# Three heads in one pass of the DeltaNet branch, with row lengths summed by ScalarE

**Profiler page.** How to read it: one execution, slowest core, us unless ns; L and a number is a source line. 1 busy time by engine, 2 the same in 40 slices (tenths; PEclk the granted TensorE clock), 3 DMA queues, 4 the chain that set the end, 5 groups by cost and what they waited for, 6 DMA issues and landing times.

```text
span 2386.0 us, 33268 instructions
## 1 busy us (share of the span) xinstructions
PE 2143.3 (90%) x13117; PEld 1662.5 (70%) x13117; DVE 1625.1 (68%) x1757; ACT 1166.4 (49%) x1086; POOL 180.1 (8%) x222
## 2 busy tenths in 40 slices
PE   6988988898879989986889999999999999999980
PEld 4666656665655668865668887787787787787770
DVE  2454445454564553325788988988988989888874
ACT  2332223222222342213467777777777777777761
POOL 1010011001100000000010000110110101001002
PEclk8988988898879999996999999999999999999995
DMA  4111011100111123333589999999999999999974
GB/s 109 37 36 36 3 36 36 37 19 10 28 27 27 37 57 93 97 128 132 205 322 375 380 373 373 367 380 370 373 382 371 372 375 369 378 371 362 374 274 186
DMA packets 164501, 495.98 MB, mean 208 GB/s; under 512 B 11896, under 2 KB 85752, under 8 KB 131608
## 3 DMA queue, kind: packets, MB, share of 16 engines
q1 hardware_dynamic: 152887, 452.72, 52.2%
q0 software_dynamic: 6912, 25.17, 2.8%
q10 hardware_dynamic: 4608, 16.78, 1.7%
HBM read 473.66 MB, written 20.97 MB: 207 GB/s over the span
## 4 chain that ended last, share of the span: by engine, by line
PE 43%; DVE 25%; DMA 18%; issue 7%; ACT 6%; DVEq 0%; SPq 0%; POOL 0%; POOLq 0%; ACTq 0%
PE ps L632 42%; DVE w L1845 15%; DMA arena<-in_w_gate_up_dram 11%; DMA arena<-in_w_down_dram 5%; ACT w L1363 4%; DVE xgT L1937 1%; DVE xs L2052 1%; DVE arena L1924 1%; DVE arena L1955 1%; PE ps L934 1%; DVE actT L1941 1%; DVE arena L1633 0%; DVE arena L1713 0%; DVE arena L1709 0%; DVE arena L1965 0%
## 5 line engine op out<-in xcount | busy, mean ns | idle before, releaser
L1845 DVE TENSOR_TENSOR w<-arena,w 128x2048 fp32r<-128x2048 f32 x384 | 869.0, 2284 | 132.4 <-ACT w L1363 131.3
L1363 ACT ACTIVATE w<-arena 128x2048 fp32r<-128x2048 f32 x384 | 733.7, 1916 | 333.4 <-DMA arena<-in_w_gate_up_dram 211.3
L632 PE MATMUL ps<-w,xgT 128*128 128x512 f32 x3072 | 722.9, 394 | 0.8 <-DVE w L1845 0.7
L632 PEld LDWEIGHTS ps<-w,xgT 128*128 128x128 f32 x3072 | 573.6, 189 | 138.5 <-issue 17.0
L632 PE MATMUL ps<-arena 64*64 64x64 f32 (+4 forms) x6048 | 628.8, 280 | 26.0 <-DVE arena L1644 7.7
L632 PEld LDWEIGHTS ps<-arena 64*64 64x64 f32 (+3 forms) x6048 | 435.2, 158 | 197.7 <-issue 150.1
L632 PE MATMUL ps<-w,actT 128*128 128x512 f32 x1536 | 366.4, 396 | 25.8 <-DVE w L1845 11.0
L632 PEld LDWEIGHTS ps<-w,actT 128*128 128x128 f32 x1536 | 287.8, 190 | 92.4 <-DVE w L1845 18.5
L573 POOL TENSOR_TENSOR waited<-ones 128x1 f32<-128x1 f32 x65 | 48.3, 742 | 1487.3 <-PE ps L1035 1013.3
L1629 DVE TENSOR_TENSOR arena<-arena,ps 128x256 f32<-128x256 f32 x64 | 26.9, 421 | 106.3 <-PE ps L632 106.3
L1783 DVE TENSOR_TENSOR cols_lo<-arena,cols_hi 128x1024 fp32r<-128x1024 f32 (+1 forms) x32 | 34.7, 1092 | 79.4 <-ACT cols_hi L1312 79.4
(11 more groups left out here) (275 smaller groups left out, 1964.6 us busy)
## 6 DMA issues: line engine op xcount, KB each, us to landing
arena<-in_w_gate_up_dram SPq DMA_DIRECT2D x256, 1024.0 KB, 6.9
arena<-in_w_down_dram SPq DMA_DIRECT2D x128, 1024.0 KB, 7.0
arena<-in_w_in_dram SPq DMA_DIRECT2D x60, 512.0 KB, 5.3
expert_rows<-arena ACTq DMA_DIRECT2D x32, 512.0 KB, 8.3
arena<-in_w_branch_b_dram SPq DMA_DIRECT2D x8, 512.0 KB, 6.1
arena<-in_w_out_dram SPq DMA_DIRECT2D x2, 2048.0 KB, 7.6
xs<-in_x_dram SPq DMA_DIRECT2D x4, 512.0 KB, 5.4
arena<-in_w_branch_a_dram SPq DMA_DIRECT2D x8, 256.0 KB, 5.5
```

The costliest lines, as they stand in the source:

```text
L632: return nc.tensor.matmul(o, lhsT, rhs, start=start, stop=stop, **kw)
L1363: A(w_hl[b][0], w_raw[b], ACT.Copy).then_inc(s(f"hi_ready{b}"), 1)
L1845: V.tensor_tensor(w_hl[b][1], w_raw[b], w_hl[b][0].bitcast(F32), ALU.subtract)\
```

**Old kernel.**

| What | Value |
|---|---|
| median of 3 runs | 2394.05 us (2387.87 to 2407.21) |
| the profiled execution | 2387.77 us, span 2386.0 us |
| TensorE busy | 2143.3 us (90%) |
| VectorE busy | 1625.1 us (68%) |
| ScalarE busy | 1166.4 us (49%) |
| mean granted TensorE clock | 0.934 |

**Reference program.**

```python
qkv = silu(centred_depthwise_conv(qkv, conv_w))       # 5 taps
q, k, v = split(qkv)
q = l2_normalize(q) * B_HEAD_DIM ** -0.5              # x * rsqrt(sum(x*x) + EPS), per token and head
k = l2_normalize(k)
# per direction, chunked: (I + strict(beta k k^T * decay))^-1 on the right-hand side, then a scan
v_new = u_i - w_i @ state
o_i = q_dec @ state + qk @ v_new
state = state * g_last + k_dec^T @ v_new
o = rms_norm(o_f + o_b, norm_w) * silu(z)
```

**Patch.** The work of a pass now belongs to three heads: the projection and convolution of head h+1, the matrices and the inverse of head h, and the scan of head h-1 (its result is scaled and transposed one pass later still). `head` on each engine interleaves them, and a `last_scan` follows the eighth pass. Buffers that two heads share are doubled, and the attention's buffers are placed elsewhere. Both directions of a round are handled together: ScalarE and VectorE take 128x512 and no longer 128x256. Projections are issued in halves of four k tiles, the z projection in four tiles, and z goes from PSUM through silu without a copy. The sums of squares are made by ScalarE from the transposed q and k with `accum_out`, 128x128 at a time, so q is now transposed as well.

On TensorE (cut; `ahead_part` is half a projection of head h+1):

```diff
-                for w in range(2):
-                    for t in range(TT):
-                        last = mm(bank(1)[:, w * TT + t:w * TT + t + 1], tile(sq[:, w, :], t), ones[:, 0:1])
-                last.then_inc(s("ss_ps"), 1)
...
-                scan(0)
-                scan(1)
-                if nxt:
-                    proj_z(hn, bn)
...
-                scan(2)
-                scan(3)
...
-                pe.wait_ge(s("tail"), 8 * h + 8)
-                for t in range(TT):
-                    last = nc.tensor.transpose(tiles_of(6)[:, t, :], yb[:, t, :], ident[:, :])
-                last.then_inc(s("ybT_ps"), 1)
-                if nxt:
-                    pe.wait_ge(s("ybT_ready"), h + 1)
+            def keys_by_token(h):
+                pe.wait_ge(s("silu_qkv"), h + 1)
+                if h:
+                    pe.wait_ge(s("cross_ready"), h)
+                for t in range(TT):
+                    last = nc.tensor.transpose(tiles_of(5)[:, t, :], tile(qkv[h % 2][:, 1, :], t), ident[:, :])
+                last.then_inc(s("k_tok_ps"), 1)
...
+            def head(h):
+                g = h - 1
...
+                keys_by_token(h)
+                queries_by_token(h)
+                key_products(h)
+                if h:
+                    solved(g, 0)
+                ahead_part(0, 0)
+                if h:
+                    out_and_state(g, 0)
+                ahead_part(0, 1)
+                if h:
+                    from_state(g, 1)
+                values_by_token(h)
+                first_powers(h)
+                if h:
+                    solved(g, 1)
+                ahead_part(1, 0)
+                squares(h, 1)
+                if h:
+                    out_and_state(g, 1)
+                ahead_part(1, 1)
+                if h >= 2:
+                    result_to_features(h - 2, 0)
+                grow(h, 1)
+                squares(h, 2)
+                if h:
+                    from_state(g, 2)
+                ahead_part(2, 0)
...
+                cross_inputs(h)
+                if h:
+                    out_and_state(g, 3)
+                proj_z(h, 3)
+                if nxt:
+                    decays(h + 1, BWD)
+                cross_blocks(h)
```

On ScalarE:

```diff
-                A(sq, qkv[b][:, 0:2, :], ACT.Square).then_inc(s("sq_ready"), 1)
+            def square_sums(w, bk):
+                for t in range(TT):
+                    last = A(sq[:, w, t * P:(t + 1) * P], tiles_of(bk)[:, t, :], ACT.Square,
+                             accum_out=sums[:, w, t:t + 1])
+                last.then_inc(s("sq_sums"), 1)
...
+                se.wait_ge(s("k_tok_ps"), h + 1)
+                square_sums(1, 5)
+                A(k_tok[h % 2], tiles_of(5), ACT.Copy).then_inc(s("k_tok_ready"), 1)
+                se.wait_ge(s("q_tok_ps"), h + 1)
+                square_sums(0, 1)
+                se.wait_ge(s("scalars_ready"), 8 * h + 1)
+                A(rt[:, :, :], ss[:, :, :], ACT.Sqrt).then_inc(s("rt_ready"), 1)
```

On VectorE the pass now reads (cut at both ends of the rounds):

```diff
+                key_scalars(h)
+                if h:
+                    new_values(g, 0)
+                    state_and_out(g, 0)
+                key_matrices(h)
+                values_and_query_scale(h)
...
+                add_power(h, 5)
+                if h:
+                    state_and_out(g, 3)
+                cross_in(h)
+                if h:
+                    sum_of_directions(g)
+                cross_out(h)
```

More of the change, by code:

```diff
@@ L159, in build @@
         junk = work.take(D)
[L162 to L176, removed]
@@ L192, in build @@
[L192 to L197, removed]
+        deltanet = Area(MIXER_FLOATS, WORK_FLOATS + 4096)
+        raw = deltanet.take(3, S + 2 * HALO)
+        cv = deltanet.take(3, S)
+        sq = deltanet.take(2, S)
+        LAST_HEAD_FREE = deltanet.at
+        qkv = [deltanet.take(3, S) for _ in range(2)]
+        sz = [deltanet.take(S) for _ in range(2)]
@@ new lines, in build @@
+        k_tok = [deltanet.take(TT, P) for _ in range(2)]
+        v_r = [deltanet.take(TT, P) for _ in range(2)]
+        qkd = [deltanet.take(2, TT, P) for _ in range(2)]
+        tT = [deltanet.take(2, TT, P) for _ in range(2)]
+        gmask = deltanet.take(2, TT, P)
+        decay = gmask
+        d_strict = deltanet.take(2, TT, P)
+        d_incl = deltanet.take(2, TT, P)
+        pw = deltanet.take(2, TT, P)
+        pwT = deltanet.take(2, TT, P)
+        pw_c = deltanet.take(2, TT, HB)
+        pwT_c = deltanet.take(2, TT, HB)
@@ L217, in build @@
         sc = [work.take(S) for _ in range(2)]
[L218 to L221, removed]
+        pr = [work.take(S) for _ in range(2)]
+        qa, ka, va = [yaT[:, 1, :]], [yaT[:, 2, :]], [split(yaT[:, 3, :], (TT, P))]
+        for _ in range(2):
+            qa.append(work.take(S))
+            ka.append(work.take(S))
+            va.append(work.take(TT, P))
+        PAIR_BUFFER = (0, 1, 2, 1)
         prT = [work.take(TT, P) for _ in range(2)]
@@ L435, in load_merge @@
                               (wa_v, PAIRS, n * P), (wb_v, KD, n * P)])
[L437 to L442, removed]
+            for h in range(BH):
+                if h >= 2:
+                    sp.wait_ge(s("proj_qkv"), 3 * (h - 1))
+                load_head(h, h % 2)
+                if h >= 2:
+                    sp.wait_ge(s("proj_z"), h - 1)
+                load_z(h, h % 2)
             for p in range(PAIRS):
                 if p < 2:
-                    sp.wait_ge(s("proj_z"), BH - 1 + p)
+                    sp.wait_ge(s("proj_qkv"), 3 * (BH - 1 + p))
                 else:
@@ L560, in _ @@
             pool.memset(raw[:, :, HALO + S:], 0.0).then_inc(s("pool_setup"), 1)
[L561 to L567, removed]
+            for b in range(2):
+                pool.memset(tT[b], 0.0).then_inc(s("tT_cleared"), 1)
+            pool.wait_ge(s("gates_dve"), 10)
+            gate_masks(0)
+            for h in range(BH):
+                masks(h)
+                if h < BH - 1:
+                    gate_masks(h + 1)
+            pool.wait_ge(s("silu_qkv"), BH)
+            pool.wait_ge(s("sq_sums"), 2 * BH)
             pool.iota(t_i, [[1, DW]], base=-(TT - 1) * P, channel_multiplier=-1).then_inc(s("pool_setup"), 1)
@@ new lines, in proj_qkv, with proj_z @@
+                for k in range(4 * half, 4 * half + 4):
+                    last = mm(bank(part % 2), wcols[b][:, part, k, :], hT[:, k, :], k == 0, k == KD - 1)
+                if half:
+                    last.then_inc(s("proj_qkv"), 1)
+            def proj_z(h, t):
+                b = h % 2
+                if t == 0:
+                    pe.wait_ge(s(f"zcols_loaded{b}"), 16 * (h // 2 + 1))
+                    if h < BH - 1:
+                        pe.wait_ge(s("raw_ready"), 3 * h + 5)
@@ L672, in proj_qkv @@
                     else:
-                        pe.wait_ge(s("raw_ready"), 3 * h + 1)
+                        pe.wait_ge(s("qkva_ready"), 2)
                 for k in range(KD):
[L675 to L680, removed]
-                for t in range(TT):
[L682 to L685, removed]
+                    last = mm(tiles_of(1)[:, t, :], hT[:, k, t * P:(t + 1) * P], wcols[b][:, 3, k, :],
+                              k == 0, k == KD - 1)
@@ L687, in pair_k @@
+                if t == TT - 1:
+                    last.then_inc(s("proj_z"), 1)
             def pair_k(p, part, k):
@@ new lines, in first_powers, with squares, block @@
+            def first_powers(h):
+                pe.wait_ge(s("pT_made"), 2 * h + 2)
+                pe.wait_ge(s("qkd_ready"), 2 * h + 2)
+                for d in (FWD, BWD):
+                    for t in range(TT):
+                        last = nc.tensor.transpose(tiles_of(6 + d)[:, t, :], pwT[:, d, t, :], ident[:, :])
+                    last.then_inc(s("pw0_ps"), 1)
+            def squares(h, n):
+                def block(a, a_c, d, t, rows):
+                    return a[rows, d, t, rows] if n == 1 else a_c[rows, d, t, :]
+                if n == 1:
+                    pe.wait_ge(s("pw0_ready"), 2 * h + 2)
+                    pe.wait_ge(s("scalars_ready"), 8 * h + 6)
+                else:
+                    pe.wait_ge(s("pw_ready"), LEVELS * h + n - 1)
+                    pe.wait_ge(s("pwT_ready"), (LEVELS - 1) * h + n - 1)
@@ L785, in head @@
                 for d in (FWD, BWD):
[L786 to L789, removed]
-                        pe.wait_ge(s("scalars_ready"), 9 * h + 7)
-                    for t in range(TT):
-                        last = nc.tensor.transpose(tiles_of(2 + d)[:, t, :], pwT[:, d, t, :], ident[:, :])
-                    last.then_inc(s(f"pw_ps{d}"), 1)
-                def squares(d, n):
-                    def block(a, a_c, t, rows):
-                        return a[rows, d, t, rows] if n == 1 else a_c[rows, d, t, :]
-                    pe.wait_ge(s(f"pw_ready{d}"), h * (LEVELS + 1) + n)
-                    if n > 1:
-                        pe.wait_ge(s(f"pwT_ready{d}"), h * (LEVELS - 1) + n - 1)
```

(216 more changed lines are left out.)

617 lines of the change are left out of this document (295 added, 322 removed).

**Estimate beforehand.** TensorE was taken to bound the DeltaNet heads: 8 x 61 - 6 + 30 = 512 us against 630 us, saving 118 us, taken as 110 us. That gave 2284 us, range 2248 to 2332 us.

**Outcome.** New time over old: 0.9483, so faster.

The changed kernel takes 2270.59 us (median of 4 runs, 2268.81 to 2274.67) against 2392.22 us before (4 runs): 0.9483 of the time, 95% interval 0.944 to 0.9527, or 121.6 us less. The forecast was 2284 us, with a range of 2248 to 2332 us. The profiled execution after has a span of 2267.1 us and a mean granted TensorE clock of 0.960, where it was 0.934.

A forecast was written before the change was run, and what follows sets the result against it.

The forecast's parts named there:

- Bound and place of the gain: DeltaNet heads, 78.7 us each: TensorE bounds by work and end gaps; serial scan and tail, 7.5 us idle, hide behind another head.
- Length of a pass: One pass over three heads: 55 us of TensorE work plus 6 us of waits, so 61 us.
- The floor of TensorE's work: In a pass: busy share times clock, 0.75 of 78.7 us, is 59 us; without 3.57 us of sums about 55 us.
- The waits: Pass's start (transposes, squares and copies, scalars, key matrices) and last cross copy behind both directions' sum: 6 us a pass.
- the 4.4 us of the forecast: ScalarE per head: eight squares with accumulator reads, 8 x (0.362 + 0.191) = 4.4 us added; ScalarE stays far below the bound.
- Passes and last scan: All heads: eight passes of 61 us, the first 6 us shorter, plus a 30 us last scan: 512 us against 630 us.
- The discount from 118 to 110 us: Whole kernel: 118 us saving lowered to 110 us because other small waits between in-order queues are likely.
- The sums: Each head's one-column sums on TensorE: 3.57 us leave its work.
- The strongest way to no gain: Three heads' fixed orders block on VectorE every round: pass 76 us, kernel near 2400 us; chance of within 1% 0.04.

**Why the prediction came out right, with two terms that missed.**

The main cause of the gain is that three heads in one pass leave TensorE hardly a wait. (A pass holds the projections of one head, the matrices and the inverse of a second and the scan of a third; the tail is VectorE's scaling of a head's result, for which TensorE waited; the sums are those of the squares of q and k.) A head took 78.5 us, of which TensorE was idle 11.3 us, and it ran at half clock right behind the longest gap and once more at the start of the scan; a full pass takes 61.56 us, idle 2.8 us, at full clock throughout. The steps between were measured by kernels that have only part of the change. With the result transposed one head later a head takes 71.7 us. With the sums by ScalarE and earlier masks as well, it takes 68.4 us and the kernel 2314.8 us. With the scan of one head beside the inverse of the next, as in the full change, it takes 61.6 us and the kernel 2270.6 us. So of 121.6 us about 50 come from taking the result off TensorE's path, some 30 from sums and masks in that order, and some 40 from the third head together with what was changed along with it: both directions of a round in one copy of 128x512, projections in halves, and z without a copy. No run has the third head without these.

What TensorE waited for between 100 and 560 us of the trace before, some six heads (us in total, times, longest), and what had to be covered:

```profile
PE ps L903 <- DVE arena L1713: 40.1, 6, 6.7
PE ps L632 <- DVE arena L1633: 8.8, 6, 1.5
PE ps L632 <- DVE arena L1644: 5.8, 6, 1.0
PE ps L632 <- ACT arena L1263: 4.7, 6, 0.8
```

and in the same stretch after, some seven passes and the start of the last scan, to which the longest of L1766 belongs:

```profile
PE ps L793 <- DVE arena L1759: 9.9, 7, 1.5
PE ps L633 <- DVE arena L1766: 6.9, 8, 1.4
PE ps L633 <- DVE arena L1748: 3.7, 7, 0.5
```

Point by point:

- Bound and place of the gain. The prediction said that TensorE bounds a head by its work and by the gaps at the head's end, and that scan and tail would hide behind another head's work. They do: the gap of 6.68 us is gone. Deferring the result alone, in the old order, saved 50.3 us. The waits for VectorE at the end of the inverse and the fall of the clock behind them were not in the prediction.
- Length of a pass. Forecast 61 us, measured 61.56 us, but two terms were off and cancelled; that the sum came out within 0.6 us is luck. The floor of TensorE's work was put at 55 us; measured is 58.76 us busy at full clock. The waits were put at 6 us; measured are 2.80 us. The step that failed is the floor: it multiplied busy time by the mean clock of the whole stretch, and much of the low clock lay on idle time (0.57 while TensorE did nothing for 6 us), and then it took off 3.57 us for the sums, a duration at the low clock; at full clock they take 1.95 us, with the transposes of q still to be paid. The price of the clock behind the tail is 4.0 us a head: with dummy products in the tail's gap of the old kernel, heads took 74.9 us where the clock stayed up and 78.9 us where it fell. The 3.4 us at 0.50 at the start of the scan cost half of that, an estimate of 1.7 us. So the 67.2 us that TensorE is busy from one result to the next are some 61.5 us at full clock, and with 1.95 us taken off and 0.44 us for the transposes of q put on, the floor comes to 60 us. The measured 58.76 us are 1.2 us less, and why is open.
- The waits. Of the two places that were named, the pass's start and the cross copy behind the sum of both directions, the second shows as 1.48 us. At the start the squares cost TensorE no wait: its next one is 0.78 us, 14 us into the pass, for a residual of the scan on VectorE. The squares' rows after (shortest/median/longest ns):

```profile
L1279 ACT ACTIVATE arena<-ps x32: 268/294/329, 308.3 to 495.2; 128x128 f32<-128x128 f32 x32
L1279 ACT ACTIVATION_READ_ACCUMULATOR arena<-ps x32: 194/229/264, 308.5 to 495.4; 128x1 f32 x32
...
308.60 0.27 ACT L1279 ACTIVATE arena<-ps 128x128 f32<-128x128 f32 x1
308.76 0.20 ACT L1279 ACTIVATION_READ_ACCUMULATOR arena<-ps 128x1 f32 x1
308.85 0.28 ACT L1279 ACTIVATE arena<-ps 128x128 f32<-128x128 f32 x1
```

  Squares and reads overlap: one starts every 0.25 us, so eight take 2.1 us and not the 4.4 us of the forecast.
- Passes and last scan. Forecast 8 x 61 - 6 + 30 = 512 us. Measured from the first key transposes to the last result's: 512.5 us. The first pass takes 55.7 us (forecast 55), the next six 61.55 us each on average (61), the eighth, which has neither decays nor projections for a next head and fills in only a part of the attention's, 55.0 us (61), and the last scan 32.6 us up to its last transposes (30), with TensorE busy 21.5 us. The short eighth pass, which the forecast did not have, offsets the rest, so the close total is luck too.
- The discount from 118 to 110 us "since other small waits are likely" was not needed. Ahead of head 0 another 6.6 us went that the forecast did not have: the kernel before begins its first sums at 73.95 us, the changed one its first transposes at 67.38 us, because head 0's z projection, which kept TensorE until 69.0 us, and the squares no longer come ahead of it.
- The sums. The prediction took them as 3.57 us of TensorE that go in every head. Something near it holds only in the old order: there ScalarE's sums alone save 3.3 us a head and 31.8 us of the kernel's time, of which the trace shows 27.0 us up to the last result. In the new order, with the sums put back on TensorE, a pass takes 61.38 us, and the kernel 2275.5 us, whose interval overlaps that of 2270.6 us. With three heads in a pass, ScalarE's sums are worth about 4 us, before head 0, and nothing in the passes.
- The strongest way to no gain was that the fixed orders block one another on VectorE at every round, with 76 us a pass. In a full pass TensorE shows no gap among the rounds but 0.54 us behind the last, and VectorE is busy 36.8 of 61.6 us.

Left open: how the 6.8 us divide that a pass is shorter than a head of the kernel with late result, ScalarE's sums and earlier masks. TensorE's idle time accounts for 5.5 - 2.8 = 2.7 us (68.38 less 62.84 busy, and 61.56 less 58.76). The clock accounts for some 1.7 us, an estimate: in that kernel it is at 0.50 for about 3.4 us in each head, behind the waits of 1.46, 0.62 and 0.97 us at the end of the inverse, and in a full pass it stays at 1.00. The remaining 2.4 us lie in time that the profile counts as busy for the same 712 records. That they are waiting hidden under the modelled ends of short products is argued, not shown, and how much of it the wider copies took away is not shown either.

**What to carry to other kernels.**

Cost a gap on TensorE with what comes behind it: here 7.5 us of idle time made the 9 us behind it run near half clock, another 4 us. Look for low clock behind clusters of short waits too. Cost an engine's floor stretch by stretch, and not as busy time multiplied by a mean clock that idle time lowers: that gave 55 us here where stretches give 60 and 58.76 were measured. When a change has two parts, ask what each is worth in the presence of the other: the sums saved 32 us in the order with gaps and about 4 us in the order without.

**What the runs showed of the hardware.**

The granted clock does not follow from the gap alone. In the old kernel every tail with 6.68 us of idle time was followed by a clock of 0.50. With 7 dummy products leaving only 0.67 and 0.78 us idle, five heads of seven kept full clock and two fell to 0.50 (one from about 228 to 234 us), with the same instructions. It also falls without a long gap: in the old order it is at 0.50 for about 3.4 us of every head behind waits of 1.46, 0.62 and 0.97 us, while in the changed kernel single waits of 1.48, 0.78 and 0.54 us leave it at 1.00. The Trainium skill, in "TensorE: Matmul & The Clock Gate", Part 1, says that the clock rests at 1.2 GHz and activity lifts it to 2.4 GHz. The trace agrees in the two levels, and in that idling lowers it.

A product with a single column is no cheaper here than one with 128. Eight such products of 128x1 (16 records) take 1.95 us at full clock, about 0.12 us a record, and four transposes of 128x128 (4 records) take 0.44 us from start to start, 0.11 us a record. In the kernel before the weight loads were busy 3.48 of the 3.50 us of the sums.
